# Unread table products on TensorE ahead of two stages of a hybrid decoder trunk

## The diff under test

`fill` writes a product of two f32 tables that lie in SBUF to a PSUM bank, and nothing reads it; the next product into the bank starts anew. In the second layer three such products come between the taking of the first projection's banks and the wait for the last tile. In both layers TensorE waits for the scattered rows to land in DRAM, and then makes five, ahead of the wait for `Xe`.

```diff
+                def fill(bank, times):
+
+                    for _ in range(times):
+                        nc.tensor.matmul(ps[:, bank, :], table("cos")[:, 0:P], table("sin")[:, 0:512], start=True, stop=True,
+                                         skip_group_check=True)
+
+                b = take(2, 2)
+                if l:
+                    fill(b, 3)
                 pe.wait_ge(s["xT_low"], (l + 1) * TILES)
-                project(2)
+                project_half(b, 0, False)
+                project_half(b, 1, False)
                 project(0)
                 project(2)
...
                 most = pe.value_load(cnt_i[0:1, l:l + 1], min_val=0, max_val=TOK)
+                wait_apart(pe, s["rows_out"], (l + 1) * (TILES * 32))
+                fill(0, 5)
                 with pe.Fori(0, PASSES) as rnd:
```

## The program it belongs to

```python
for l in range(DEPTH):
    proj = jnp.einsum('btd,de->bte', x, w_in[l])          # 3584 columns
    xa, ga, qb, fb, vb, gb, qc, kc, vc, gc = jnp.split(proj, pts, axis=-1)
    ya, h_new, conv_new = _rglru_mixer(xa, ga, ...)
    yb, sb_new = _hgrn2_mixer(qb, fb, vb, gb, ...)
    yc, sc_new = _retention_mixer(qc, kc, vc, gc, ...)
    y_mix = jnp.einsum('bte,ed->btd', jnp.concatenate([ya, yb, yc], axis=-1), w_out[l])
    x = _layernorm(ALPHA * x + y_mix, ln1_g[l], ln1_b[l])
    x = _layernorm(ALPHA * x + _moe(x, ...), ln2_g[l], ln2_b[l])   # 16 experts, 2 of them a token
```

## Where the time went without the edit

| | |
|---|---|
| time of the profiled execution | 1506.27 us |
| its span | 1504.4 us |
| PE busy | 1263.0 us (84%) |
| DVE busy | 1004.0 us (67%) |
| PE before `Xe` lands (L1017) | idle 56.8 us in 3 waits, the longest 28.9 us |
| PE before the transposes of x (L617) | idle 43.9 us in 8 waits |
| first layer: load of `Xe` issued | at 405.70 us |
| first layer: first transpose of `Xe` | at 409.62 us |
| first layer: transposes of the pair's second expert | from 412.33 us |
| first layer: first expert product (L1035) | at 414.06 us |
| first layer: granted clock of 416 to 417, 417 to 418, 418 to 419 us | 0.50, 0.54, 1.00 |

### Its profile

One profiled execution on the slowest core, in us unless ns is written; L12 is line 12 of the kernel. 1 busy time (PEld: TensorE's weight loads), 2 busy tenths in 40 slices (PEclk: granted clock), 3 DMA queues, 4 the chain that ended last, 5 costly groups with the idle time before them and its releaser, 6 DMA issues.

```text
span 1504.4 us, 23232 instructions
## 1 busy us (share of the span) xinstructions
PE 1263.0 (84%) x8184; PEld 1113.6 (74%) x8184; DVE 1004.0 (67%) x1284; ACT 805.6 (54%) x875; POOL 172.9 (11%) x176
## 2 busy tenths in 40 slices
PE   6999999887199999999169999998853999999960
PEld 6999898787187777777169998988852877777750
DVE  3598534256288888887755984342662888888958
ACT  3544424133078888886326444241323888888851
POOL 5012322000600000000200122210002000000011
PEclk8999989798599999999579999997976999999985
DMA  9535321141679999997502223211416999999933
GB/s 267 194 113 154 102 88 57 60 168 42 216 285 389 388 386 399 387 387 295 183 24 63 74 83 101 88 57 60 168 56 229 375 391 388 392 389 388 400 125 137
DMA packets 124525, 321.52 MB, mean 214 GB/s; under 512 B 12058, under 2 KB 57824, under 8 KB 124320
## 3 DMA queue, kind: packets, MB, share of 16 engines
q1 hardware_dynamic: 102288, 248.02, 44.9%
q10 hardware_dynamic: 11728, 42.11, 7.6%
q0 software_dynamic: 10432, 30.36, 6.0%
HBM read 278.17 MB, written 42.31 MB: 213 GB/s over the span
## 4 chain that ended last, share of the span: by engine, by line
PE 51%; DVE 17%; issue 13%; ACT 9%; DVEq 4%; DMA 3%; ACTq 2%; POOL 1%; POOLq 0%; SPq 0%
PE ps L631 15%; PE ps L1058 9%; PE ps L897 7%; DVE ws L1960 5%; PE ps L1035 5%; PE ps L639 4%; ACT ws L1375 3%; DVE ws_more L1960 2%; PE ps L682 2%; DVEq L2086 1%; PE ps L1017 1%; PE ps L820 1%; DMA xd<-x,di 1%; POOL xd L563 1%; ACT L1446 1%
## 5 line engine op out<-in xcount | busy, mean ns | idle before, releaser
L631 PE MATMUL ps<-xsT,ws 128*128 128x260 f32 x2112 | 272.9, 293 | 7.6 <-DVE ws L1556 4.0
L631 PEld LDWEIGHTS ps<-xsT,ws 128*128 128x128 f32 x2112 | 268.3, 198 | 12.9 <-issue 7.3
L1035 PE MATMUL ps<-ws,XeT 128*128 128x512 f32 x1152 | 276.6, 396 | 0.7 <-DVE XeT L2096 0.7
L1035 PEld LDWEIGHTS ps<-ws,XeT 128*128 128x128 f32 x1152 | 215.7, 190 | 46.7 <-issue 1.1
L1960 DVE TENSOR_TENSOR ws<-raw,ws 128x1024 fp32r<-128x1024 f32 x128 | 152.4, 1221 | 14.6 <-ACT ws L1375 13.4
L1577 DVE TENSOR_TENSOR ws<-raw,ws 128x1024 fp32r<-128x1024 f32 x64 | 89.2, 1431 | 87.9 <-ACT ws L1121 86.4
L897 PE MATMUL ps<-ws,xsT 128*128 128x256 f32 (+1 forms) x960 | 128.6, 299 | 16.2 <-DVE xsT L1888 10.8
L1375 ACT ACTIVATE ws<-raw 128x1024 fp32r<-128x1024 f32 x128 | 129.7, 1056 | 22.2 <-PE ps L1058 15.6
L897 PEld LDWEIGHTS ps<-ws,xsT 128*128 128x128 f32 (+1 forms) x960 | 119.8, 186 | 23.4 <-issue 12.5
L1960 DVE TENSOR_TENSOR ws<-raw_a,ws 128x1024 fp32r<-128x1024 f32 x96 | 112.0, 1220 | 3.2 <-ACT ws L1375 3.1
L1375 ACT ACTIVATE ws<-raw_a 128x1024 fp32r<-128x1024 f32 x96 | 98.7, 1058 | 13.1 <-PE ps L1035 13.1
(11 more groups left out here) (365 smaller groups left out, 1818.5 us busy)
## 6 DMA issues: line engine op xcount, KB each, us to landing
raw<-in_exp_w_up SPq DMA_DIRECT2D x96, 512.0 KB, 8.4
raw<-in_exp_w_gate SPq DMA_DIRECT2D x64, 512.0 KB, 8.3
raw<-in_w_in SPq DMA_DIRECT2D x56, 512.0 KB, 5.7
raw_b<-in_exp_w_gate SPq DMA_DIRECT2D x48, 512.0 KB, 8.6
raw_a<-in_exp_w_down SPq DMA_DIRECT2D x48, 512.0 KB, 5.1
raw_b<-in_exp_w_down SPq DMA_DIRECT2D x48, 512.0 KB, 7.9
raw_a<-in_exp_w_up SPq DMA_DIRECT2D x32, 512.0 KB, 8.4
raw<-in_exp_w_down SPq DMA_DIRECT2D x32, 512.0 KB, 8.4
```

Source lines behind the costliest of these rows:

```text
L631: op = nc.tensor.matmul(ps[:, b + 2 * c + th, 0:HALF], w[a][:, k, c * P:(c + 1) * P], xsT[:, bb, 4 * half + k, th * HALF:(th + 1) * HALF], ...
L1035: op = nc.tensor.matmul(ps[:, 2 * e + m, :], XeT[:, bb, e, 2 * q + kk, :], w[a][:, kk, :], start=q + kk + i3 == 0, stop=q == 3 and kk == 1 ...
```

## Timing with the edit

The edit hardly moved the run time (+0.42%).

| kernel | median, us | lowest to highest | ratio to the kernel before, 95% interval |
|---|---|---|---|
| before | 1502.09 | 1498.11 to 1506.76 (20 runs) | |
| changed | 1509.33 | 1502.47 to 1512.09 (20 runs) | 1.0042, 1.0032 to 1.0053 |

The kernel became slower: by 6.3 us by the ratio (4.8 to 8.0 us), by 7.2 us between the medians. The profiled execution of the changed kernel took 1506.02 us, among the shortest of its 20; that of the kernel before took 1506.27 us, among its longest. Their spans are 1504.2 and 1504.4 us. So the two spans compared as wholes would say "no change", and the trace has to be read stage by stage.

The account below looks back on a forecast made before the run. TensorE, leaving idleness at 1.2 GHz, was taken as what the end waits for at both places. Terms of 0.7 us slower, 0.4 faster and 2 slower summed to 2.3 us slower: 1504.4 us, range 1499 to 1510.

Parts of the forecast that it names:

- The price of a product: All added products: 512 columns take about 0.85 us at 2.4 GHz and 1.7 us at 1.2 GHz, priced from the gates.
- When the clock rises: Second head: the clock was expected to rise about 4.3 us after the banks are free at about 766.2 us.
- Second head: Second layer's first projection: three fills end near 771.0 instead of a start at 767.56, against 2.7 lost before; net 0.7 us slower.
- First layer's experts: First expert product at 415.6 at full clock; before, 414.06 with 1.9 lost at half clock; net 0.4 us faster.
- Second layer's experts: Clock already up at the first product, 1156.27; only a delay is left, start near 1158.4; net 2 us slower.
- an earlier rise would let transfers run ahead: Projection and experts free weight buffers sooner; first two places give 3 us each, last costs nothing: 1496 us; no own chance.
- the products wouldn't raise the clock: All three places: fills don't raise the clock, each stage starts 3.6 to 5 us late, 1513 us; no own chance.

## Afterwards

### Why the kernel became slower, and where the prediction held and missed

The main cause is that the added products run longer than the gap they were put into, so TensorE starts its real work late, and the higher clock gives back less than the delay. Their number at the landing of the scattered rows shows it. With none at the second layer's head and two behind the landing in each layer the kernel took 1501.25 us (ratio to the kernel before 0.9991, 0.9979 to 1.0003), with five 1505.24 us (1.0019, 1.0007 to 1.0031), with ten 1516.48 us (1.0088, 1.0069 to 1.0108). With one at the head and two at each landing the ratio was 1.0006 (0.9993 to 1.0019), where three and five gave 1.0042 (1.0032 to 1.0053). All these kernels take the projection's banks early and wait for the landed rows on TensorE, so these two parts of the change aren't the cause.

The predicted time was 1504.4 us in a range of 1499 to 1510; the median measured is 1509.33 us. The direction and the mechanism, a delay that the clock gives back only in part, were right. The size was not: 2.3 us were forecast and 6.3 us came. The time lies in the range by 0.7 us, which is owed to the width of the range and not to the sum, and a change within 0.3% was called likeliest (0.62), with slower by over 0.3% at only 0.26. Term by term:

- **The price of a product**, 0.85 us at 2.4 GHz and 1.7 us at 1.2 GHz, held: in the changed kernel's first layer the weight loads of the added products, two to a product, start 0.85 us apart at a granted clock of 0.50 (400.75, 401.60, 402.45 us) and 0.43 us apart at 1.00 (405.68, 406.11 us), and five more per layer at full clock delayed the first expert product by 4.4 us, 0.88 us for each. The row it was read from, four f32 products of 260 columns in 1.91 us, gives 0.94 us for 512 columns and not 0.85.
- **When the clock rises.** It was taken as 4.3 us after the first added product, an estimate of the author's. In the changed kernel it was 3.1 us at the head, 5.7 and 2.9 us at the landings, and 5.6 us in the trace with the head products alone. Over all 14 such places in the seven traces it was 2.9 to 3.6 us at ten and 5.6 or 5.7 us at four, and at none near 4.3: a single figure was the wrong form. The same five products at a landing had it after 2.9 to 5.7 us.
- **Second head, forecast 0.7 us slower.** This term was too small. The stage from the last tile's transposes to the gates took 42.5 us in the kernel before and 41.6 to 42.6 us in the four other traces that have no products at the head, mean 42.1; with three products it took 42.9 and 44.1 us, 1.4 us more. Timed with the head's three products alone, the kernel was 2.1 us slower (0 to 4.4). The forecast set a delay of 3.4 us against 2.7 us that the first projection had lost at half clock, and the 2.7 us was mis-sized. It came from one trace, in which the projection ran 5.4 us at half clock; in the four others this stretch was 3.0, 3.7, 3.7 and 5.2 us. Over all five it is 4.2 us, so 2.1 us were there to be won, and 3.4 less 2.1 is near the 1.4 us measured. The delay itself was 2.5 and 3.2 us from start to start, or 3.1 and 4.2 us to the end of the last added product's record.
- **First layer's experts, forecast 0.4 us faster.** In the traces five products change the way from the issue of the load to the next head by 0.2 us (355.5 and 356.7 against 355.4, 356.1 and 356.3): delay and clock cancel, nearly as the sum had it. The timings are less kind: both landings cost 2.9 us, the second alone 0.8 us, so 2.1 us would fall to the first, with intervals of about 1.8 us either way on each number. That the term is a gain isn't borne out. Here too the loss at half clock came from the trace with the longest stretch, 3.9 us behind the first expert product; the two other traces without products at this place have 3.7 and 1.8 us.
- **Second layer's experts, forecast 2 us slower.** The traces show it: from the issue of the load to the end 351.6, 351.7 and 351.9 us with five products, against 349.9 and 350.1 without, 1.7 us. The timing of this place alone, 0.8 us (-0.9 to 2.6), can't tell it from less. In the kernel before the clock had risen at 1155.2 us, by the row of 1154 to 1156 us in the earlier trace rows, and the first expert product started at 1156.27 us, so nothing was there to win.
- **The rivals.** That an earlier rise would let transfers run ahead and give 1496 us fell: the fastest variant, two products at the landings, has 1501.25 us. That the products wouldn't raise the clock, 1513 us, fell too: the changed kernel had a granted clock of 1.00 behind all three places, from 406, 764 and 1150 us on.

What stays open: the traces place 0.2 + 1.4 + 1.7 = 3.3 us of the 6.3 (4.8 to 8.0), the single timings 2.1 + 2.9 = 5.0. The rest may lie in the second layer's mixing stage, where the changed kernel's trace lost 3.0 us behind the gates; between 774 and 1100 us it had 41.0 us at 1.2 GHz against 34.1 us before, and half the difference, 3.4 us, would explain it. That the products bring this about isn't shown: the kernel with two products at each landing lost 2.7 us there (37.6 us at 1.2 GHz) and was no slower in all, and the one with two at each landing and one at the head lost nothing (30.7 us). With one trace for each kernel, and 5.5 us of spread in a stage that no added product precedes, it can't be settled. Ten products cost 10.3 us more than five by timing and 4.4 + 4.5 = 8.9 us by the traces, which the intervals don't tell apart.

### What to carry to other kernels

Two unread products of 512 f32 columns took 3.5 us at 1.2 GHz where the rows took 3.2 to 4.2 us to land, and one stood at the head in a gap of 1.3 us, and neither cost anything that the timing shows (ratios of 0.9991 and 1.0006). Five at each landing started the transposes 7.2 and 5.8 us behind the issue of the load in the changed kernel, and cost 2.9 us where they stood alone. So in a case like this the author would choose the number of such products by their time at the low clock, here 1.7 us each, held against the shortest landing that the traces show. What overran was paid in full: five products more delayed the first expert product by 4.4 us, and the stages that hold the landings were 4.4 and 4.5 us longer. What the clock gave back at the second head was 2.1 us in one trace and 1.6 us in the other; worked out from the low stretches of 3.0 to 5.4 us that the projection had without added products, it is at most their half, 1.5 to 2.7 us. At the second layer's experts, where the clock had risen 1.1 us before the first expert product anyway, nothing came back. In the first layer with two products a further wait undid the rise: in its 2.38 us the granted clock fell from 1.00 to 0.50. How long the work ran at the low clock took several traces to read here: one gave 5.4 us, and others 3.0 to 5.2. For a loss of a few microseconds in a kernel with a clock that rises and falls, compare the traces by stages from a common event, since the spans as wholes hid it here.

### What the runs showed of the hardware that wasn't expected

The f32 product of 128x512 that `fill` makes is two records of TensorE (26 for thirteen in the changed kernel); ten products at the landing moved the transposes to 10.4 us behind the issue of the load, five to 6.0, so each costs 0.88 us at 2.4 GHz. Behind the first added product of a group the clock rose after 2.9 to 3.6 us at ten places and after 5.6 or 5.7 us at four. The same instructions ahead of any change took 379.7 to 385.2 us in eight traces, with 61.4 to 71.3 us of them at 1.2 GHz.
